# First layer: two modulation units beside each projection unit, and another order for GpSimd's key scaling and the out-projection's first low parts

**Profiler page.** The page is one execution under the profiler, slowest core; times in us unless marked ns, Lnnn a source line. Parts: engine busy times, 40 slices in busy tenths (PEclk is TensorE's granted clock), DMA queues, the critical chain, the costliest instruction groups (busy, mean ns, idle before and its releaser), DMA issues.

```text
span 1609.6 us, 22774 instructions
## 1 busy us (share of the span) xinstructions
PE 1568.1 (97%) x8730; PEld 1343.8 (83%) x8730; DVE 911.8 (57%) x1440; ACT 591.1 (37%) x970; POOL 651.5 (40%) x356
## 2 busy tenths in 40 slices
PE   6899999999999999999999999999999999999999
PEld 2688888988888888888888888888897788888887
DVE  5778977766764756455454567686644432333322
ACT  4622247752522121222212344434753422323222
POOL 0436588922433322233222453337004444444442
PEclk9999999999999999999999999999999999999999
DMA  9333213024234444344442533232002233323332
GB/s 330 125 106 131 73 27 121 15 88 123 73 105 123 127 131 131 95 141 131 128 125 89 164 98 91 66 92 70 14 1 79 79 92 94 102 91 102 94 98 98
DMA packets 170616, 163.43 MB, mean 102 GB/s; under 512 B 6672, under 2 KB 134176, under 8 KB 170528
## 3 DMA queue, kind: packets, MB, share of 16 engines
q1 hardware_dynamic: 170528, 162.20, 32.4%
HBM read 160.08 MB, written 2.10 MB: 101 GB/s over the span
## 4 chain that ended last, share of the span: by engine, by line
PE 88%; DVE 4%; issue 2%; ACT 2%; DMA 1%; POOL 1%; SPq 0%; POOLq 0%; ACTq 0%; DVEq 0%
PE psA L2082 10%; PE psA L2084 10%; PE psA L2083 10%; PE psB L2082 10%; PE psB L2083 10%; PE psB L2084 10%; PE ps L2057 4%; PE psS L1679 2%; PE psA L1866 2%; PE psB L1866 2%; PE psA L1868 2%; PE psB L1868 2%; PE psA L1867 2%; PE psB L1867 2%; PE ps L1679 1%
## 5 line engine op out<-in xcount | busy, mean ns | idle before, releaser
L567 POOL TENSOR_TENSOR Wlo<-raw,Whi 128x1024 fp32r<-128x1024 f32 x156 | 380.0, 2437 | 759.4 <-ACT Whi L736 750.7
L736 ACT ACTIVATE Whi<-raw 128x1024 fp32r<-128x1024 f32 x181 | 191.8, 1059 | 694.9 <-PE psB L2084 353.3
L2082 PE MATMUL psB<-Ahi,Whi 128*128 128x512 f32 (+1 forms) x432 | 154.5, 358 | 1.6 <-POOL Wlo L716 0.9
L2082 PE MATMUL psA<-Ahi,Whi 128*128 128x512 f32 (+1 forms) x424 | 152.1, 359 | 3.1 <-DVE Alo L1200 1.5
L2083 PE MATMUL psB<-Alo,Whi 128*128 128x512 f32 (+1 forms) x432 | 153.8, 356 | 0.0
L2084 PE MATMUL psB<-Ahi,Wlo 128*128 128x512 f32 (+1 forms) x432 | 153.7, 356 | 0.0
L2083 PE MATMUL psA<-Alo,Whi 128*128 128x512 f32 (+1 forms) x424 | 150.7, 355 | 0.0
L2084 PE MATMUL psA<-Ahi,Wlo 128*128 128x512 f32 (+1 forms) x424 | 150.7, 355 | 0.0
L1320 DVE SCALAR_TENSOR_TENSOR X<-psB,modT,X 128x256 f32<-128x256 f32 (+1 forms) x104 | 67.2, 665 | 129.5 <-PE psB L2084 129.4
L2082 PE MATMUL psA<-Hhi,Whi 128*128 128x512 f32 (+1 forms) x368 | 132.7, 361 | 3.1 <-DVE X L1320 2.9
L2083 PE MATMUL psA<-Hlo,Whi 128*128 128x512 f32 (+1 forms) x368 | 131.7, 358 | 0.0
(11 more groups left out here) (371 smaller groups left out, 3578.4 us busy)
## 6 DMA issues: line engine op xcount, KB each, us to landing
raw<-in_w_ff_dram SPq DMA_DIRECT2D x135, 512.0 KB, 4.0
modraw<-in_w_mod_dram SPq DMA_DIRECT2D x72, 512.0 KB, 4.0
raw<-in_w_in_dram SPq DMA_DIRECT2D x36, 512.0 KB, 3.7
modst<-in_w_mod_dram SPq DMA_DIRECT2D x16, 512.0 KB, 6.8
raw<-in_w_out_dram SPq DMA_DIRECT2D x16, 512.0 KB, 3.6
modat<-in_w_mod_dram SPq DMA_DIRECT2D x8, 512.0 KB, 4.2
macc<-in_w_ff_dram SPq DMA_DIRECT2D x5, 512.0 KB, 3.4
Xin<-in_x_dram SPq DMA_DIRECT2D x8, 256.0 KB, 7.8
```

The source lines that it names most:

```text
L567: nc.gpsimd.tensor_tensor(Wlo[:, s, :], raw[:, s, :], Whi[:, s, :], ALU.subtract).then_inc(S["lo_done"], 1)
L736: nc.scalar.activation(whis[slot], raws[slot], ACT.Copy).then_inc(S["hi_done"], 1)
L2082: mm(dst[:, c0:c1], wh, hi_[:, i, c0:c1], start=first, stop=False)
```

**Starting point.**

| what | value |
| --- | --- |
| time before, median of 3 | 1611.65 us (1610.78 to 1611.93) |
| profiled execution: time, span | 1611.76 us, 1609.6 us |
| TensorE busy | 1568.1 us (97%) |
| VectorE busy | 911.8 us (57%) |
| ScalarE busy | 591.1 us (37%) |
| GpSimd busy | 651.5 us (40%) |
| TensorE in the chain that ended last | 88% |
| DMA | 163.43 MB, mean 102 GB/s |
| TensorE's granted clock, 58 to 345 us | 1.00 |

**Reference program.**

```python
for l in range(DEPTH):
    mod_lat = jnp.split((silu_c @ w_mod[l] + b_mod[l])[:, None, :], N_MOD, axis=-1)
    mod_ctx = jnp.split((silu_cc @ w_mod[l] + b_mod[l])[None, None, :], N_MOD, axis=-1)
    a_lat = modulate(x, norm1_g[l], mod_lat[0], mod_lat[1])
    a_ctx = modulate(h, norm1_g[l], mod_ctx[0], mod_ctx[1])
    m_lat, m_ctx = token_mixers(a_lat, a_ctx, w_in[l], w_out[l], ...)
    x = x + mod_lat[2] * m_lat
    x = x + mod_lat[5] * sq_relu_mlp(modulate(x, norm2_g[l], mod_lat[3], mod_lat[4]), w_ff1[l], w_ff2[l])
...
# in token_mixers
aq, ak, av, rq, rk, rv, rgf, rgb, fu = split_proj(a_lat @ w_in)
...
# retention, per chunk: keys scaled by zeta, values; head_group_norm takes the mean off the output
new_state = (state * chunk_decay[None, :, None, None]
             + jnp.einsum('bjhd,bjhe->bhde', kc * zeta[None, :, :, None], vc))
```

**Patch.** In layer 0 SyncE loads two modulation units beside each of the projection units 4 to 9 (before: one beside each of 4 to 15), and VectorE works through two in each step from 2 to 7. The three `mod_sums` of TensorE move from behind units 7, 11 and 15 to behind units 5, 7 and 9, and the `mod_reduce` from steps 8, 12 and 16 to 6, 8 and 10. The squares of the queries move from steps 6 and 7 to 7 and 8; centring the values moves from step 17 to 16, the last query tile's scaling from 16 to 17. In both layers GpSimd no longer makes the low parts of the out-projection's first two units before it scales the keys, but after the retention's gates. SyncE's loads of the masks move ahead of the out-projection's third weight load (before: behind it).

```diff
--- before.py
+++ after.py
@@ -190,6 +190,7 @@
     DFT_FIRST = [28, 101]
     MID = 33
     LATE = 41
+    SUMS_AT = (6, 8, 10)
     WALK = [[4, 5, 0, 1, 2, 3], [5, 4, 3, 2, 1, 0]]
     HPOS = [0, 2, 1, 3]
 
@@ -468,8 +469,9 @@
                 dst = (r2 if u < 16 else r4)((u0 + u) % 2)
                 if u0 + u >= 2:
                     w_load(u0 + u, (u0 + u) % 2, dst, proj_src(l, u), False)
-                if l == 0 and 4 <= u < 16:
-                    beside(12 + u)
+                if l == 0 and 4 <= u < 10:
+                    beside(8 + 2 * u)
+                    beside(9 + 2 * u)
 
             wo = a["w_out"][l].rearrange("(k p) n -> p k n", p=P)
             for u in range(2):
@@ -485,7 +487,7 @@
                 src = a["dft_lat"][k] if k < NL else a["dft_ctx"]
                 sp.dma_start(dft_home(l, k)[:, 0:2 * FL if k < NL else 4 * FC], src).then_inc(mod_in[(w + k % 3) % 2], 16)
             for u in range(2, UO):
-                if u == 3:
+                if u == 2:
                     sp.wait_ge(S["xq_ready"], 2 * (l * NT + TT[l]))
                     sp.wait_ge(S["sc_ready"], l * NT + TT[l])
                     for i in (0, 1):
@@ -639,9 +641,8 @@
                         pool.wait_ge(S["rq_ready" if i <= 4 else "rk_ready"], i if i <= 4 else i - 4)
                     rotate(Pk[:, i % 4, 256:512] if i < 4 else Pr[:, i % 4, 0:256], i % 4, evac_index[0, 1 if i < 4 else 2, i % 4],
                            S["rq_ready" if i < 4 else "rk_ready"])
-                low_parts(18, UP + 2)
             else:
-                low_parts(BASE[1] + 2, BASE[1] + UP + 2)
+                low_parts(BASE[1] + 2, BASE[1] + UP)
 
             pool.wait_ge(S["prep_act"], 15 * (l + 1))
             pool.wait_ge(S["unit_done"], UP * (l + 1))
@@ -698,6 +699,7 @@
                 pool.wait_ge(S["g_gate"], r + 1)
                 nc.gpsimd.tensor_tensor(sum_at(t), cent_at(t)[:, 0:256], cent_at(t)[:, 256:512], ALU.add).then_inc(S["ro_ready"], 1)
             uf = BASE[l] + UP + UO
+            low_parts(BASE[l] + UP, BASE[l] + UP + 2)
             if l == 0:
                 pool.wait_ge(S["sc_ready"], NT)
                 for i in range(8):
@@ -1393,20 +1395,20 @@
                     .then_inc(S["v_ready"], 1)
 
             if l == 0:
-                work = {2: [(prep_gains, l)], 5: [(prep_masks, l)] + [(fourier_copy, 0)], 6: [(q_squares, t) for t in (0, 1, 2)], 7: [(q_squares, t) for t in (3, 4, 5)],
+                work = {2: [(prep_gains, l)], 5: [(prep_masks, l)] + [(fourier_copy, 0)], 7: [(q_squares, t) for t in (0, 1, 2)], 8: [(q_squares, t) for t in (3, 4, 5)],
                         9: [(k_squares,)], 11: [(qk_roots,), (qk, 0)], 12: [(qk, 1)], 13: [(qk, 2)], 14: [(qk, 3)], 15: [(qk, 4)],
-                        16: [(qk, 5)], 17: [(centre, t) for t in range(NT)]}
+                        16: [(centre, t) for t in range(NT)], 17: [(qk, 5)]}
             else:
                 work = {3: [(q_squares, t) for t in range(NT)], 4: [(prep_gains, l)], 6: [(prep_masks, l)], 8: [(k_squares,)],
                         9: [(qk_roots,)] + [(rq, t) for t in range(NL)] + [(qk, 0), (qk, 1)],
                         12: [(rk, t) for t in range(NL)] + [(centre, t) for t in range(NT)], 14: [(qk, t) for t in (2, 3, 4, 5)]}
             for u in range(2, UP):
                 if l == 0:
-                    if u in (8, 12, 16):
-                        mod_reduce(0, u // 4 + 2, u // 4)
+                    if u in SUMS_AT:
+                        mod_reduce(0, SUMS_AT.index(u) + 4, SUMS_AT.index(u) + 2)
                     if u == 4:
                         dve.wait_ge(*a_lo(0, KT - 1))
-                    for w in ((14 + u,) if u < 14 else ()):
+                    for w in ((12 + 2 * u, 13 + 2 * u) if u < 8 else ()):
                         dve.wait_ge(mod_in[w % 2], 16 * mod_loads(w))
                         mod_unit(S["mod_used"], w - MOD0, w - 8, w % 4, modraw[:, w % 2, :], maccs[w // 4 % 2])
                 for f, *args in work.get(u, []):
@@ -1874,7 +1876,7 @@
                     spread(4)
                 if l == 0 and u == 4:
                     fourier_weights(0)
-                for c in ([u // 4 + 3] if l == 0 and u in (7, 11, 15) else []):
+                for c in ([SUMS_AT.index(u + 1) + 4] if l == 0 and u + 1 in SUMS_AT else []):
                     pe.wait_ge(S["prep_wd"], 2)
                     pe.wait_ge(S["mod_evac"], c)
                     mod_sums(S["mod_used"], 4 * c + 3 - MOD0, 4 * c - 5, maccs[c % 2])
```

**After the run.** About level: a run takes 0.4% more time than it did.

| | before | with the change |
| --- | --- | --- |
| median of 6 runs | 1611.22 us (1610.41 to 1613.33) | 1617.80 us (1615.94 to 1620.05) |
| ratio | | 1.004, 95% interval 1.003 to 1.005 |
| profiled execution: time, span | 1611.76 us, 1609.6 us | 1616.37 us, 1614.5 us |

What follows compares the result with a forecast made beforehand. The prediction took TensorE to set the time in layer 0's projection. Its terms, +2.8 (unit 17 before the gains), +2.5 (late Fourier copy) and -0.3 (saved waits), gave about +5.0 us: 1616.6 us, range 1612.6 to 1619.4.

Steps and rivals of the forecast that it cites:

- TensorE sets the time of the projection: Projection of layer 0: TensorE is busy but for short waits, so whatever delays it there stays in the end time.
- modulation unit 17 ahead of the rotary gains: Layer 0 projection: VectorE's 2.74 us unit before prep_gains delays ScalarE's copy of group 0; TensorE loses about 2.8 us.
- the Fourier copy comes 2 to 3 us late: Behind projection unit 5: VectorE's copy, behind units 20 to 23, ends near 104 to 105 us; +2 to +3 us.
- the sum: Whole kernel: +2.8 +2.5 -0.3, or about +5.0 us.
- the later low parts of the out-projection cost nothing: GpSimd's low parts end well before attention does, so their delay should cost nothing.
- The forecast's way to the other side: Fourier copy in time, quieter GpSimd at attention's start lets VectorE give back two microseconds; ends at 1612.5 us, not slower.
- earlier key scaling and centring return little: End of the projection: they can only return waits there, which were 0.5 us and for another copy.
- the two delays: Layer 0 projection: unit 17 before prep_gains, +2.8 us, and first modulation sums waiting for the Fourier copy, +2 to +3 us.
- two main terms: Layer 0 projection: +2.8 us from unit 17 before prep_gains, +2.5 us from the wait for the Fourier copy.

**Why the prediction was right, and where its sum was off.**

The direction and the time were right: 1616.6 us was forecast, 1617.8 us measured, inside the range of 1612.6 to 1619.4. The main cause of the slowdown is the order of VectorE's work in the projection of layer 0. Two short pieces that TensorE ends up waiting for (the rotary gains, by way of ScalarE's decay tables and its copy out of PSUM, and the Fourier copy) had come to stand behind extra modulation units. With both moved ahead of those units, and nothing else of the change undone, the kernel took 1611.33 us against 1611.77 us before and 1617.98 us for the change on the same chip.

- That TensorE sets the time of the projection, so that a delay there stays in the end time: right. Its waits in that stretch were under 2 us each before. The end of the projection moved by 6.3 us in the profiles, the start of the out-projection by 7.5 us and the span by 4.9 us. The 2.6 us between the last two is no gain of the change: from the start of the out-projection to the end the eight profiles of all variants take 1266.8 to 1270.9 us, and that of the kernel before is near the top.
- That modulation unit 17 ahead of the rotary gains delays TensorE by 2.8 us: right, 2.94 us in the profiles (the wait went from 0.98 to 3.94 us). The method was to take the unit's own duration, 2.74 us, and follow it through the engines' program orders to an instruction that TensorE was already waiting for. That it matches so closely is in part luck: the three other profiles with the gains in their old place have 1.4 us for this wait, and the four with unit 17 first 3.9 to 4.3 us.
- That the Fourier copy comes 2 to 3 us late: right in kind and nearly in size. It ended at 105.0 us (forecast 104 to 105), and TensorE waited 1.8 and 2.0 us in the two profiles. With the copy moved ahead of two units the wait was gone and the kernel took 1615.2 us.
- Left out of the sum was what a long wait does to the matmuls behind it. After 3.94 us of idle time they ran at 1.2 GHz for a while, which took 1.3 us. In a second execution of the change, and with its modulation part alone, the same happened behind both the first wait and the 2.0 us wait for the Fourier copy. The stretch from unit 4 to the end of the projection was 5.5 us longer than before in that second execution, and only 2.0 us of it is waiting; most of the other 3.5 us is slow matmuls. This is the largest term that the sum lacked. It differs from one execution to the next, but it does not explain why the times of the changed kernel lie 4 us apart: those of the kernel before lie 5.4 us apart in twenty runs.
- That the later low parts of the out-projection cost nothing: wrong, though by little. They finish long before they are needed, but GpSimd's modulation work in attention, whose load is issued behind them, starts 10.6 us later. It then still runs when VectorE does a small instruction of attention (8 columns): that takes 1.63 us where it took 0.17, ScalarE waits 1.10 us for it and TensorE 1.17 us for ScalarE. The stretch up to the out-projection took 139.4 to 139.7 us in the six profiles with this part, 138.3 and 138.6 us in the two without. In the whole time that is not resolved: 1612.67 against 1611.61 us with this part alone, where the interval of the ratio (0.9999 to 1.0019) still holds no change. The forecast's way to the other side, that a quieter GpSimd at the start of attention gives 2 us back, did not come: attention got longer.
- That earlier key scaling and centring return little: right, the wait at the end of the projection was 0.5 us before and after. I had counted 0.3 us for it, and it was nothing.
- The sum added the two delays as if they were independent. It came out right only because both were present. With the first taken away alone (the gains back ahead of unit 17), TensorE reached the Fourier copy 3.8 us earlier, waited 8.2 us for it, and the kernel took 1621.33 us, 3.4 us more than with both delays. The time of the copy is set by VectorE's own chain of the eight units ahead of it, with loads issued only when a buffer is free and GpSimd's low parts beside them, and not by when TensorE comes; it even ended 2.6 us later, as VectorE idled 1.6 us longer for loads and lost 0.8 us more beside GpSimd.

So the forecast of 5.0 us more had its two main terms right and lacked 1.3 to 3.5 us of slow matmuls and 1.2 us in attention; that it came as near as it did to the measured 6.6 us is partly luck.

It stays open how much of the 1.2 us of the GpSimd part survives in the whole time: with both pieces moved and that part kept, attention was 1.2 us longer in the profile, yet the median was level with before (ratio 1.000, 0.999 to 1.0009).

**What to carry to other kernels.**

Before work is packed more densely on an engine that is not the bottleneck, list the small results of that engine which the bottleneck waits for, and keep them ahead of the bulk: here 2.7 us of bulk ahead of one of them cost 2.9 us of waiting and 1.3 us of slow matmuls behind it. Two such waits in a row are not a sum: removing the first alone can make the kernel slower, so price each by the time at which the awaited instruction ends (here that made it 3.4 us slower). Work of an engine that nobody waits for can cost too when it moves: ask what it will run beside afterwards. Here GpSimd's work came 10.6 us later and cost TensorE 1.2 us, by way of VectorE and ScalarE.

**What the runs showed of the hardware that was not expected.**

- A wait of 3.9 us was followed by six matmuls of 512 columns 0.43 us apart, at the lower level of the clock. Waits of 0.98 and 1.4 us were followed by matmuls at the upper level only. So was a wait of 1.8 us some 20 us behind a longer one, but two of 2.0 us at the same place were followed by matmuls at the lower level (granted clock 0.74 and 0.83 in the two stretches of 4 us of one, 0.68 and 0.89 in those of the other).
- Four modulation instructions of VectorE with two inputs in SBUF take 2.74 us alone and 4.8 to 4.9 us where a GpSimd subtraction of 2.4 or 2.8 us runs meanwhile: VectorE loses most of the latter's time. The Trainium skill, "GPSIMD Engine Reference", section "1. Specifications", lists the SBUF interfaces as shared with VectorE where an instruction of that engine has two SBUF inputs; this trace agrees, with 2.1 us for each such meeting.
- A short instruction can lose as well: one of 8 columns, 0.17 us alone, lasted 1.63 us beside a GpSimd addition of 2.7 us and ended with it, in all six profiles in which the two met.
